# The last quarter of an MLP in another order, squares added first, and later states

**Profiler page.** One profiled execution on the slowest core, in us unless ns is written; L12 is line 12 of the kernel. 1 busy time (PEld: TensorE's weight loads), 2 busy tenths in 40 slices (PEclk: granted clock), 3 DMA queues, 4 the chain that ended last, 5 costly groups with the idle time before them and its releaser, 6 DMA issues.

```text
span 1609.1 us, 25308 instructions; the slowest of 8 cores (1603.7 to 1609.1 us)
## 1 busy us (share of the span) xinstructions
PE 1519.9 (94%) x8592; PEld 721.6 (45%) x8592; DVE 792.4 (49%) x1237; ACT 645.5 (40%) x1072; POOL 260.1 (16%) x266
## 2 busy tenths in 40 slices
PE   4899988998999999999999999998999999999993
PEld 1345544443444444444444345443444444444441
DVE  2465655569424443342367755669334433431547
ACT  2356674136930301303675322247811301304665
POOL 1100111456000000000244000064000000000342
PEclk9999999999999999999999999999999999999996
DMA  9323014896331232033006000090333033000012
GB/s 141 61 79 53 1 53 165 239 246 104 53 53 17 37 53 46 8 53 53 1 1 106 1 1 5 4 157 1 53 53 52 2 53 53 1 1 1 27 79 112
DMA packets 36030, 91.74 MB, mean 57 GB/s; under 512 B 2976, under 2 KB 5664, under 8 KB 33856
## 3 DMA queue, kind: packets, MB, share of 16 engines
q0 software_dynamic: 27760, 54.69, 21.3%
q1 hardware_dynamic: 8144, 35.43, 6.1%
HBM read 127.10 MB, written 17.70 MB: 90 GB/s over the span
## 4 chain that ended last, share of the span: by engine, by line
PE 84%; DVE 4%; issue 4%; ACT 3%; DMA 2%; POOL 1%; DVEq 0%; ACTq 0%; POOLq 0%
PE pb L551 67%; PE pb L403 4%; PE pb L467 3%; DMA ring<-gla_w_in 2%; PE pb L393 2%; PE pb L556 2%; PE pb L509 2%; DVE xf L1068 1%; PE pb L605 1%; PE pb L603 1%; ACT xb L775 1%; DVE xf L1077 1%; PE pb L363 0%; PE pb L516 0%; PE pb L366 0%
## 5 line engine op out<-in xcount | busy, mean ns | idle before, releaser
L551 PE MATMUL pb<-xb,ring 128*128 128x512 bf16 x2816 | 615.3, 380 | 4.8 <-DVE hq L1141 4.5
L551 PE MATMUL pb<-hq,ring 128*128 128x512 bf16 x2560 | 562.8, 379 | 0.0
L551 PEld LDWEIGHTS pb<-xb,ring 128*128 128x128 bf16 x2816 | 274.8, 98 | 335.7 <-issue 9.0
L551 PEld LDWEIGHTS pb<-hq,ring 128*128 128x128 bf16 x2560 | 249.5, 98 | 298.0 <-issue 0.3
L1108 DVE TENSOR_TENSOR xf<-xf,pb 128x512 f32<-128x512 f32 x198 | 135.7, 686 | 237.0 <-PE pb L551 232.2
L814 ACT ACTIVATE sqt<-pb 128x512 f32<-128x512 f32 x132 | 78.9, 598 | 376.5 <-PE pb L551 368.9
L1094 DVE SCALAR_TENSOR_TENSOR hq<-pb,sqt 128x512 bf16<-128x512 f32 x132 | 91.3, 692 | 140.2 <-ACT sqt L814 140.2
L1235 POOL TENSOR_TENSOR xb<-xf 128x512 bf16<-128x512 f32 x64 | 85.0, 1328 | 326.1 <-DVE xf L1108 262.3
L1112 DVE SCALAR_TENSOR_TENSOR xf<-xf,prx,pb 128x512 f32<-128x512 f32 x96 | 71.4, 745 | 132.6 <-PE pb L551 132.6
L803 ACT ACTIVATE sqt<-pb 128x512 f32<-128x512 f32 x132 | 77.3, 586 | 137.8 <-PE pb L551 136.4
L1077 DVE TENSOR_TENSOR xf<-xf,rst 128x512 f32<-128x512 f32 x128 | 108.5, 851 | 1.6 <-ACT rst L765 1.6
(11 more groups left out here) (185 smaller groups left out, 1116.7 us busy)
## 6 DMA issues: line engine op xcount, KB each, us to landing
ring<-mlp_w_up POOLq DMA_DIRECT2D x8, 2048.0 KB, 17.1
ring<-mlp_w_down POOLq DMA_DIRECT2D x8, 2048.0 KB, 16.0
S<-sg SPq DMA_DIRECT2D x16, 512.0 KB, 6.8
xf<-xt SPq DMA_DIRECT2D x4, 2048.0 KB, 14.6
gs<-S SPq DMA_DIRECT2D x16, 512.0 KB, 9.5
yt<-xf SPq DMA_DIRECT2D x8, 1024.0 KB, 3.9
ring<-conv_w_in POOLq DMA_DIRECT2D x3, 2048.0 KB, 15.5
xb<-xt POOLq DMA_DIRECT2D x4, 1024.0 KB, 12.2
```

The source lines that it names most:

```text
L551: ins = pe.matmul(pb[b][:, :], lhsT=wts(name)[:, c, m * 128:(m + 1) * 128], rhs=src[:, c, :], start=(c == 0), stop=(c == NCH - 1))
```

**Old kernel.**

- time, median of 3 runs: 1609.78 us (1608.66 to 1610.08)
- the profiled execution: 1610.14 us
- its span on the slowest core: 1609.1 us (cores 1603.7 to 1609.1)
- granted TensorE clock, by core: 0.982 to 0.984
- TensorE busy: 1519.9 us, 94%
- VectorE busy: 792.4 us, 49%
- ScalarE busy: 645.5 us, 40%
- GpSimd busy: 260.1 us, 16%
- chain that ended last: TensorE 84%, VectorE 4%, issue 4%, ScalarE 3%, DMA 2%, GpSimd 1%

**Computes.**

```python
def layer_norm(x, g, b):
    xf = x.astype(jnp.float32)
    mu = jnp.mean(xf, axis=-1, keepdims=True)
    var = jnp.mean(jnp.square(xf - mu), axis=-1, keepdims=True)
    return ((xf - mu) * lax.rsqrt(var + LN_EPS) * g.astype(jnp.float32) + b.astype(jnp.float32)).astype(x.dtype)

def gla_mixer(x, s0, w_in, w_gate_up, b_gate, norm_g, w_o):
    ...
    o, s = gla_core(q, k, v, g, s0.astype(jnp.float32))
    o = o * lax.rsqrt(jnp.mean(jnp.square(o), axis=-1, keepdims=True) + RMS_EPS) * norm_g.astype(jnp.float32)
    o = o.reshape(bsz, t, GLA_DV).astype(x.dtype) * jax.nn.silu(r)
    return o @ w_o, s.astype(s0.dtype)

def conv_mixer(x, buf, w_in, w_conv, w_out):
    ...
    bg, cg, h = jnp.split(x @ w_in, 3, axis=-1)
    u = cg * h
    full = jnp.concatenate([buf.astype(u.dtype), u], axis=1)
    conv = full[:, 0:t, :] * w_conv[0]
    for i in range(1, CONV_WIDTH):
        conv = conv + full[:, i:i + t, :] * w_conv[i]
    return (bg * conv) @ w_out, full[:, -(CONV_WIDTH - 1):, :].astype(buf.dtype)

def mlp(x, w_up, w_down):
    return jnp.square(jax.nn.relu(x @ w_up)) @ w_down

def trunk(...):
    ...
    for i in range(DEPTH):
        j = i // N_MIXERS
        if i % N_MIXERS == 0:
            h, s = gla_mixer(x, gla_states[j], gla_w_in[j], gla_w_gate_up[j], gla_b_gate[j], gla_norm_g[j], gla_w_o[j])
            new_gla.append(s)
        else:
            h, s = conv_mixer(x, conv_bufs[j], conv_w_in[j], conv_w_conv[j], conv_w_out[j])
            new_conv.append(s)
        x = layer_norm(ALPHA * x + h, ln1_g[i], ln1_b[i])
        x = layer_norm(ALPHA * x + mlp(x, mlp_w_up[i], mlp_w_down[i]), ln2_g[i], ln2_b[i])
    return x, jnp.stack(new_gla), jnp.stack(new_conv)
```

**Modification.** The last quarter runs up of tiles 0, 1, 2, down of tiles 0, 1, 2, up of the samples and of tile 3, down of the samples and of tile 3. LayerNorm's lists follow the new order. In tile 3's last LayerNorm GpSimd does the multiplies of pieces 1, 3, 5, 7 in place of VectorE, and its second half is stored in two pieces of two. In every LayerNorm GpSimd adds the squares of a pair first and the sums behind them. The samples' states begin at gate group 19 in place of 17 and 18. The mask of the scan has its own semaphore, and is copied ahead of the first scan.

```diff
-    woven("up13", "dn13", 1)
+    for name, t in (("up13", 0), ("up13", 1), ("up13", 2), ("dn13", 0), ("dn13", 1), ("dn13", 2), ("up13", SMP), ("up13", 3),
+                    ("dn13", SMP), ("dn13", 3)):
+        tile(name, t)
...
-LN_TILES = [(ln, t) for ln in range(4) for t in range(5)]
+WOVEN_GROUPS = [g for g in LIN if g[0] in WOVEN_UP]
 LN_NAME = {v: k for k, v in LN_OF.items()}
+LN_TILES = sorted([(ln, t) for ln in range(4) for t in range(5)], key=lambda a: POS[LN_NAME[a[0]], a[1], 0])
...
+    def by_pool(ln, t, c):
+
+        return (ln, t) == (3, 3) and c % 2 == 1
...
-        seq_at.setdefault(18 + s * 14 // 16, []).append(s)
+        seq_at.setdefault(19 + s * 13 // 16, []).append(s)
...
-            if g == 17:
+            if g == 19:
...
-                    act.wait_ge(*s_n.got(ln, t, c))
+                    act.wait_ge(*(s_np if by_pool(ln, t, c) else s_n).got(ln, t, c))
...
-                elif m < 2 and t < SMP or t == SMP:
-                    act.wait_ge(*s_hqa.got(name, t - 1, 6 + m))
                 else:
-                    act.wait_ge(*s_hqa.got(name, t, m - 2))
+                    act.wait_ge(*s_hqa.got(*WOVEN_GROUPS[WOVEN_GROUPS.index((name, t, m)) - 2]))
...
-                    act.wait_ge(*s_stat.got(ln, 3, 5))
+                    act.wait_ge(*s_stat.got(ln, 2 if ln == 3 else 3, 5))
...
-        dve.tensor_copy(out=scanm[:], in_=scf[:])
...
+                    if gi == 0:
+                        dve.wait_ge(*s_scf.got())
+                        dve.tensor_copy(out=scanm[:], in_=scf[:]).then_inc(*s_scm.tick())
+                        dve.wait_ge(*s_scm.got())
...
-                for c in [c for c in range(NCH) if ln_last(ln, t) + lag_of(ln, c) + 1 == i]:
+                for c in [c for c in range(NCH) if ln_last(ln, t) + lag_of(ln, c) + 1 == i and not by_pool(ln, t, c)]:
...
+            for c in (1, 3, 5, 7):
+                if ln_last(3, 3) + lag_of(3, c) + 1 == i:
+                    if c == 1:
+                        pool.wait_ge(*s_rstd.got(3, 3))
+                    pool.wait_ge(*s_d.got(3, 3, c))
+                    pool.tensor_tensor(out=xf[3][:, c, :], in0=xf[3][:, c, :], in1=rst[(5 * 3 + 3) % 2][:, :],
+                                       op=ALU.mult).then_inc(*s_np.tick(3, 3, c))
...
                 elif m % 2:
-                    pool.tensor_tensor(out=xb[t][:, m // 2, :], in0=xf[t][:, m - 1, :], in1=xf[t][:, m, :],
-                                       op=ALU.add).then_inc(*s_zb.tick(ln, t, m))
                     if m >= 4:
                         pool.wait_ge(*s_stat.got(ln, t, m - 4))
+                    elif ln == 3 and t == 3:
+                        pool.wait_ge(*s_stat.got(ln, SMP, 7))
                     elif t:
                         pool.wait_ge(*s_stat.got(ln, t - 1, m + 4))
                     elif ln:
@@ -1243,6 +1259,8 @@
                     pool.wait_ge(*s_zsq.got(ln, t, m))
                     pool.tensor_tensor(out=zsq[m // 2 % 2][:, :], in0=zsqf[t][0][:, :], in1=zsqf[t][1][:, :],
                                        op=ALU.add).then_inc(*s_zsp.tick(ln, t, m))
+                    pool.tensor_tensor(out=xb[t][:, m // 2, :], in0=xf[t][:, m - 1, :], in1=xf[t][:, m, :],
+                                       op=ALU.add).then_inc(*s_zb.tick(ln, t, m))
...
-        sp.dma_start(out=scf[:], in_=cst_d[:, C_SCAN:C_SCAN + 512]).then_inc(*s_cst.tick(by=16))
+        sp.dma_start(out=scf[:], in_=cst_d[:, C_SCAN:C_SCAN + 512]).then_inc(*s_scf.tick(by=16))
...
+        for t in (0, 1, 2, SMP, 3):
+            if t == SMP:
+                sp.wait_ge(*s_n.got(3, SMP, 3))
+                sp.dma_start(out=yt[:, 16384:16896], in_=xf_all[:, 16384:16896]).then_inc(*s_yd[SMP].tick(by=16))
+                continue
+            for first, last in ((0, 3), (4, 7)) if t < 3 else ((0, 3), (4, 5), (6, 7)):
+                sp.wait_ge(*s_y.got(t, last))
+                lo, hi = t * 4096 + first * 512, t * 4096 + (last + 1) * 512
+                sp.dma_start(out=yt[:, lo:hi], in_=xf_all[:, lo:hi]).then_inc(*s_yd[t].tick(last, by=16))
         for t in range(4):
-            for half in range(2):
-                if t == 3 and half == 1:
-                    sp.wait_ge(*s_n.got(3, SMP, 3))
-                    sp.dma_start(out=yt[:, 16384:16896], in_=xf_all[:, 16384:16896]).then_inc(*s_yd[SMP].tick(by=16))
-                sp.wait_ge(*s_y.got(t, 4 * half + 3))
-                lo = t * 4096 + half * 2048
-                sp.dma_start(out=yt[:, lo:lo + 2048], in_=xf_all[:, lo:lo + 2048]).then_inc(*s_yd[t].tick(half, by=16))
-        for t in range(4):
-            sp.wait_ge(*s_yd[t].got(1))
+            sp.wait_ge(*s_yd[t].got(7))
```

More of the change, by code:

```diff
@@ L254, in emit @@
     s_glw2 = sig("s_glw2")
+    s_scf, s_scm = sig("s_scf"), sig("s_scm")
     s_cst, s_glw, s_ms, s_prx, s_idb = sig("s_cst"), sig("s_glw"), sig("s_ms"), sig("s_prx"), sig("s_idb")
@@ L276, in emit @@
     s_stat, s_msq, s_var, s_lnl, s_rstd = sig("s_stat"), sig("s_msq"), sig("s_var"), sig("s_lnl"), sig("s_rstd")
-    s_d, s_n, s_lxb, s_y = sig("s_d"), sig("s_n"), sig("s_lxb"), sig("s_y")
+    s_d, s_n, s_np, s_lxb, s_y = sig("s_d"), sig("s_n"), sig("s_np"), sig("s_lxb"), sig("s_y")
     s_cg, s_u, s_hal, s_tl, s_a2, s_a1, s_a0, s_cy = (sig("s_cg"), sig("s_u"), sig("s_hal"), sig("s_tl"), sig("s_a2"),
```

**Forecast.** TensorE was taken to bound the kernel nearly to the end, then the last LayerNorm on VectorE. The terms -3.3 - 7 + 3 - 2 took 1609.8 to about 1600.5 us, range 1595.5 to 1605.0.

**After the run.** The edit cost 1.2% of the run time.

The changed kernel takes 1629.11 us against 1609.22 before, as medians of all executions: ratio 1.0125, 95% interval 1.0111 to 1.0138, about 20 us slower. The profiled execution took 1627.33 us; its span on the slowest core (core 3) is 1626.3 us.

What follows compares the result with a forecast made beforehand.

Steps and rivals of the forecast that it cites:

- Squares first gives 2 us back: In every LayerNorm, GpSimd adding squares before sums shortens the 11.1 us of waits for its squares: about -2 us.
- strongest way to the other side: Dense VectorE steps, sums added last and an unchanged wait for the states give about 1615 us; slower had chance 0.03.
- dense steps on VectorE: Last quarter, tiles in a row: VectorE falls behind by 0.55 us in each step, costing 9 us over two tiles.
- Three down tiles in a row cost 3 us: Last quarter: subtraction, multiply and addition, about 2 us on VectorE in every 1.75 us step, cost about 3 us.
- The tail gains 7 us: End: last store starts about 8.5 us after tile 3's inverse deviation instead of 16.0; -7 in all.
- States later give 3.3 us: Middle: states two gate groups later put about 3.5 us of work into TensorE's 3.9 us wait for their banks: -3.3.
- the split wait: Start: the mask's own semaphore gives nothing there, since the weights' transfer bounds the start.

**Why the prediction was wrong.**

**The main cause.** The change made the kernel about 20 us slower (1628.7 against 1609.2), because GpSimd adds the squares of each pair first and the sums behind them. With that order alone undone the changed kernel takes 1609.4 us, 19.3 less; with that order alone put into the kernel before it takes 1624.1, 15 more. It acts in two ways:

- The sums leave the shadow of ScalarE. Before, GpSimd added the sums while ScalarE squared, and waited for the squares only 7.3 us in all. Now it waits for the squares first, and the sums of a tile's last pair, which TensorE needs before its statistics, come 1.3 us behind them. TensorE's wait for sums went from 2.0 us to 21.2 on one core. With sums first for a tile's last pair alone the wait is 2.1 again and the kernel takes 1619.0: this part is 9.7 us.
- VectorE's multiplies stand still for GpSimd's adds, and with the new order for longer. A multiply by the inverse deviation reads two SBUF operands; it takes 0.68 us alone, and where it begins inside an add of GpSimd it ends 0.55 after that add. As many meet an add in either order (39 before and after on one core), but earlier in its course, and the mean of all multiplies went from 0.85 to 0.94 us. Where tiles with a LayerNorm stand in a row, an addition, a subtraction and such a multiply (0.75, 0.74 and 0.94) come to more than the 1.73 us that TensorE takes for a group. When the multiplies read a PSUM bank instead, they take 0.68 each, and the kernels with sums first in the last pair and in all pairs, 9.6 us apart until then, end at 1599.7 and 1600.4. This part is what was left of the 19.3.

The Trainium skill, "SBUF — State Buffer", section "SBUF: two separate sides", states that a VectorE operation with two SBUF inputs and a GpSimd operation that reads SBUF take a shared pair of ports as an exclusive lock, and that the loser blocks fully. By that rule a multiply that begins inside an add waits for the add's end, and the trace agrees: 37 of the 39 such multiplies of the changed kernel on one core end 0.55 us after the add, and VectorE's 198 adds with a PSUM operand never took over 0.69.

**Squares first gives 2 us back: the step that failed.** The prediction took the 11.1 us of waits for GpSimd's squares and concluded that earlier squares shorten them. It did not ask what the sums had cost until then, which was next to nothing (TensorE waited 2.0 us for them), since they filled time in which GpSimd would have waited for ScalarE; the later sums it counted in the last tile alone, as 1 us. The term was put at -2 and is +15 (on the kernel before) to +19 (in the changed one). The prediction had a mechanism for half of it in its strongest way to the other side: sums added last cost 1 us in each of 16 tiles, besides 9 for dense steps on VectorE. That way it gave as about 1615, but its own terms, -7 for the tail, +9 and +16, make about 1628 on top of 1609.8 (1626 if squares first keeps its -2): a slip in the sum hid how far up the rival lay. That it comes so close to the measured 1628.7 is in part luck, since the waits for sums were half of the 19.3, two tiles of the 16 lost nothing and the states did gain. The multiplies' share was not seen, although their mean of 851 ns stood on the page before, beside 0.68 in the timeline.

**Three down tiles in a row cost 3 us: mis-sized, and on another engine.** Without the new order of the adds the new order of the quarter costs 11.0 us, up to the last down matmul, on one core. VectorE's steps were the reason that was given, but TensorE waits only 0.6 us for VectorE there, and 2.1 for GpSimd's squares. The longest wait, 4.4, is for ScalarE, which the prediction left out: tile 2's affines fall into the groups of up of tile 3, and make them steps of 1.91 us against TensorE's 1.73. With multiplies that don't stand still the wait is 5.0. In the changed kernel TensorE's granted clock was 0.50 (the 1.2 GHz level) for 3.5 us behind this wait. Before, there were no waits in this stretch; the other 4 us are TensorE's own, at a mean granted clock of 0.97 in place of 1.00, and how much of them is the clock was not measured.

**The tail gains 7 us: the mechanism right, the size in part.** From the last down matmul to the end it went from 28.3 to 21.1 us with sums first (7.2). In the changed kernel itself it went to 23.4 (4.9): the sums added last cost 2.3 there, where 1 was forecast. From the inverse deviation to the last store 8.5 us were forecast; 8.7 were measured to the last affine, just ahead of that store. GpSimd's last multiply took 1.59 us there, where 1.3 was taken.

**States later give 3.3 us: right.** TensorE's wait of 3.9 us for the states' banks went to 0.7, and the later states with the split wait on the mask, and nothing else, give 3.2 us (1605.8). That the split wait adds nothing to it was not tried by itself.

By terms: -3.2 for the states, +3.6 for the new last quarter (on one core 11.0 lost and 7.2 gained) and +19.3 for the order of the adds. Each is the step from one measured kernel to the next, so that they add up to the whole is no check; each is uncertain by about 2 us.

**What to carry to other kernels.**

Before an in-order engine's two pieces of work are swapped, look at what each of them fills: the one that seems to be in the way may run in time that is otherwise idle, and the swap then puts it on the path whole. Where GpSimd and VectorE work side by side, compare each operation's mean with its shortest time; here a mean above it on multiplies with two SBUF operands came from standing still for GpSimd, and a PSUM operand took them out of it. Tiles packed together to shorten a tail must be costed for each engine that serves them, also for the work that falls into the groups behind.

**What the runs showed that was not expected.**

- The multiplies' standstill is large also with the old order of adds: when the multiplies read a PSUM operand, the changed kernel with sums first went from 1609.4 to 1600.4 us, 9.0 us, while 124 multiplies became 22.4 us shorter on one core (106.4 to 84.0).
- It goes both ways: a GpSimd add that begins inside a multiply took 1.72 us in place of 1.27. On one core of the changed kernel 30 of 128 adds took over 1.32 us, and all 30 began inside a VectorE operation with two SBUF operands.
- After TensorE had waited 4.4 us its granted clock was 0.50 (1.2 GHz) for at least 3.5 us, and 24 matmuls took 7.7 us instead of 5.2.
- The order of the adds cost nothing where tiles of up stand between the tiles of down: the stage with two such tiles took 424.3 us in either order, and the woven last quarter of the kernel before took 120.2 us to its last down matmul, with squares first 120.1. What was lost there came behind, at the end.
